# Moving the shift of the caches from the projection stage to the feed-forward stage

### What does this kernel compute?

```python
# the projection, and the mixers that use its columns
h = x * (1.0 + sc_m) + sh_m
q_a, kvc, kvs, kvw, g_a, p_b, q_c, k_c, v_c, g_mrg = _split(h @ lp['w_in'], IN_SPLITS)
...
# the caches of the sample group: the old rows move up by the 4 new ones, and are outputs
kvw_full = jnp.concatenate([past['nsa_win'], kvw], axis=3)
new['nsa_win'] = kvw_full[:, :, :, -n_pref_w:]
...
kv_full = jnp.concatenate([buf, kv_g], axis=3)          # buf: (8, 2, 4, 128 | 512 | 2048, 64)
new['dil%d' % gidx] = kv_full[:, :, :, -n_pref:]
...
# the feed-forward, the last stage
hf = x * (1.0 + sc_f) + sh_f
f_gate, f_up = jnp.split(hf @ lp['w_ffn1'], 2, axis=-1)
f = (jax.nn.silu(f_gate) * f_up) @ lp['w_ffn2']
x = layer_norm(DEEPNORM_ALPHA * x + g_f * f, lp['ln2_g'], lp['ln2_b'])
```

### What does the change do?

The copies no longer stand in the projection's GpSimd program. The same 92 transfers are issued on the same queue in the feed-forward: the first 61 as pieces 1 to 43 of the first product are done, and the other 31 as pieces 45 to 56 are done, behind GpSimd's work on the residual rows in program order. `m["copied"]` is awaited at the end of the program in both.

```diff
@@ projection
-def shift_caches(eng, proj, a, copied):
-    pieces = cache_pieces(a)
-    first, last = 15, len(proj.tiles) - 2
-    for i, (dst, src) in enumerate(pieces):
-        n = first + i * (last - first) // len(pieces)
-        yield proj.at(n)
-        eng.wait_ge(proj.done, 2 * n)
-        eng.dma_start(dst, src).then_inc(copied, 16)
...
             @block.gpsimd
             def _(pool):
-                weave(mix.pool(pool), shift_caches(pool, proj, a, m["copied"]))
+                weave(mix.pool(pool))
@@ trunk, GpSimd's program
                 pool.wait_ge(xout, 16 * 5)
+                pieces = cache_pieces(a)
+                early = 2 * len(pieces) // 3
+
+                def copy(n, first, last, n0, n1):
+                    pool.wait_ge(wdone, n)
+                    for dst, src in pieces[first + (n - n0) * (last - first) // (n1 - n0):first + (n + 1 - n0) * (last - first) // (n1 - n0)]:
+                        pool.dma_start(dst, src).then_inc(m["copied"], 16)
+
+                for n in range(1, N1):
+                    copy(n, 0, early, 1, N1)
                 pool.wait_ge(wdone, N1)
...
                 for e in range(5):
                     pool.wait_ge(yx, e + 1)
                     pool.tensor_tensor(y[0:tok(e), e, :], y[0:tok(e), e, :], rowb[0:tok(e)], ALU.add).then_inc(ydone, 1)
+                for n in range(N1 + 1, LAST - 3):
+                    copy(n, early, len(pieces), N1 + 1, LAST - 3)
```

### Where does the old version spend its time?

One profiled execution on the slowest core, in us unless ns is written; L12 is line 12 of the kernel. 1 busy time (PEld: TensorE's weight loads), 2 busy tenths in 40 slices (PEclk: granted clock), 3 DMA queues, 4 the chain that ended last, 5 costly groups with the idle time before them and its releaser, 6 DMA issues. The chain is left out here.

```text
span 2006.5 us, 38598 instructions
## 1 busy us (share of the span) xinstructions
PE 1747.3 (87%) x16126; PEld 1523.4 (76%) x16126; DVE 1089.9 (54%) x1843; ACT 564.1 (28%) x1198; POOL 425.2 (21%) x525
## 2 busy tenths in 40 slices
PE   4998798988999877987788799777799999999998
PEld 1998788877888777987777445455597899999776
DVE  3123666777666315676566455455387544444456
ACT  1225332332212212332222465522363400000000
POOL 0001900000001304221111368844300000000500
PEclk7999989998999997988898899878899999999999
DMA  6537764452545738765665651187675233223322
GB/s 236 143 120 204 194 204 130 133 171 91 171 128 190 259 121 291 196 202 155 162 144 122 248 208 42 53 270 265 246 223 176 78 92 94 86 85 116 108 95 76
DMA packets 299299, 317.58 MB, mean 158 GB/s; under 512 B 108245, under 2 KB 250989, under 8 KB 293750
## 3 DMA queue, kind: packets, MB, share of 16 engines
q1 hardware_dynamic: 269878, 183.18, 30.6%
q0 software_dynamic: 29248, 131.93, 20.1%
HBM read 287.56 MB, written 79.71 MB: 183 GB/s over the span
## 5 line engine op out<-in xcount | busy, mean ns | idle before, releaser
L302 PE MATMUL inp_acc<-hh,inp_wh 128*128 128x272 f32 (+1 forms) x1072 | 342.2, 319 | 33.1 <-DVE inp_wl L274 18.4
L302 PE MATMUL inp_acc<-hh,inp_wl 128*128 128x272 f32 (+1 forms) x1072 | 316.0, 295 | 0.0
L302 PE MATMUL inp_acc<-hl,inp_wh 128*128 128x272 f32 (+1 forms) x1072 | 315.6, 294 | 0.0
L302 PEld LDWEIGHTS inp_acc<-hh,inp_wh 128*128 128x128 f32 (+1 forms) x1072 | 207.6, 194 | 55.0 <-issue 28.4
L274 DVE TENSOR_TENSOR inp_wl<-inp_w,inp_wh 128x1024 fp32r<-128x1024 f32 (+1 forms) x67 | 81.2, 1212 | 247.9 <-ACT inp_wh L454 247.5
L302 PEld LDWEIGHTS inp_acc<-hl,inp_wh 128*128 128x128 f32 (+1 forms) x1072 | 208.4, 194 | 3.4 <-issue 3.1
L302 PEld LDWEIGHTS inp_acc<-hh,inp_wl 128*128 128x128 f32 (+1 forms) x1072 | 207.3, 193 | 0.4
L564 POOL DMA_DIRECT2D out_dram<-in_cache_dil_dram x84 | 43.0, 515 | 529.4 <-PE inp_acc L302 508.9
L1405 PE MATMUL cmp_pH<-cmp_RTh,cmp_w1h 128*128 128x256 f32 (+1 forms) x512 | 151.4, 296 | 0.0
L1405 PE MATMUL cmp_pH<-cmp_RTl,cmp_w1h 128*128 128x256 f32 (+1 forms) x512 | 148.2, 289 | 0.0
L1405 PE MATMUL cmp_pH<-cmp_RTh,cmp_w1l 128*128 128x256 f32 (+1 forms) x512 | 147.8, 289 | 0.0
(11 more groups left out here) (564 smaller groups left out, 3845.7 us busy)
## 6 DMA issues: line engine op xcount, KB each, us to landing
inp_w<-in_w_in_dram SPq DMA_DIRECT2D x66, 512.0 KB, 6.0
trk_w<-in_w_ffn_dram SPq DMA_DIRECT2D x66, 512.0 KB, 3.9
out_dram<-in_cache_dil_dram POOLq DMA_DIRECT2D x64, 511.0 KB, 5.5
sdi_kv<-in_cache_dil_dram SPq DMA_DIRECT2D x192, 86.0 KB
ringA<-in_w_ada_dram SPq DMA_DIRECT2D x16, 1024.0 KB, 7.9
PT<-inp_o SPq DMA_DIRECT2D x58, 272.0 KB, 3.9
ada_wada<-in_w_ada_dram SPq DMA_DIRECT2D x8, 1024.0 KB, 17.6
out_dram<-in_cache_dil_dram POOLq DMA_DIRECT2D x16, 508.0 KB, 8.0
```

The lines of the kernel that those rows point to most:

```text
L302: i = pe.matmul(out, l, r, start=(first and n == 0), stop=(last and n == 2))
```

### How fast was the old version?

| what | value |
|---|---|
| median of 3 runs | 2013.41 us (2001.12 to 2014.81) |
| the profiled execution's own time | 2008.34 us |
| its span | 2006.5 us |
| PE busy | 1747.3 us (87%) |
| DVE busy | 1089.9 us (54%) |
| POOL busy | 425.2 us (21%) |
| granted TensorE clock, mean | 0.938 |
| HBM read and written | 287.56 MB and 79.71 MB |
| copies issued (all 92) | between 162.1 and 722.6 us of the span |

### What did the forecast say?

The prediction took TensorE to set the pace. From 2013.4 us it subtracted 4 us for the mixer and GpSimd and added 3 us of stall, giving about 2012 us, no change, range 1995 to 2036 us.

### Did it help?

The kernel now needs 1.4% more time.

The changed kernel is slower: 2037.86 us as the median of 10 runs (2029.26 to 2044.67), beside 2013.20 us for the kernel before (10 runs, 2001.12 to 2016.94). The ratio is 1.0135, with a 95% interval of 1.0108 to 1.0162. The profiled execution took 2033.34 us, with a span of 2031.5 us, 25.0 us over the span before.

What follows compares the result with a forecast made beforehand.

Steps and rivals of the forecast that it cites:

- The projection gains nothing from shorter weight loads: Projection: moving 92 copies (47 MB) out removes contention but hardly a wait; shorter weight landings gain nothing.
- 4 us to the mixer's small transfers and GpSimd's freer program: Mixer's small dependent transfers and GpSimd's program, which no longer stops for the projection: 4 us gained.
- The first product has room for 61 copies: Feed-forward's first product: 61 copies (31 MB) over 43 weight pieces, loads three pieces ahead; no wait expected.
- The slack of a load in the second product, put at 5.3 us: Second product: load needed about two pieces later, 11.1 - 3.9 - about 1.9 us of splitting leaves some 5.3 us.
- Some loads will land after 9 us and more; I put 3 us of TensorE stall for it: Second product: 31 late copies (15.8 MB) beside the weight loads delay some loads, costing 3 us of TensorE stall.
- the 13 copies that it expected in one burst: Second product: GpSimd's additions end near 1905 us, so about 13 copies come at once.
- a way to slower: Loads sharing engines with the burst land in 12 us for a dozen pieces, 2 to 3 us stall each: about 2038 us.
- argument from 322 against 297 GB/s: Second product: copies at 237 GB/s plus 85 GB/s there make 322, above the 297 GB/s of the fullest stretch.

Runs made afterwards that it cites:

- run 52: Not a label: 52 counts packets. The run meant: changed kernel, late copies on ScalarE's queue, 4 rows outermost; 2081.07 us (long runs) or 2090.24 us (short), which one unstated.

### Why was the prediction wrong?

The prediction was no change, 2012 us within 1995 to 2036 us; the kernel took 2037.9 us, beside 2013.2 us. The main cause: in the feed-forward's second product 31 copies, 20 of them in one burst, ran on the DMA engines together with the weight loads, and five loads in a row took 13.6 to 23.2 us where they had taken about 3.9; TensorE waited 23.6 us for what hung on them. With all 92 copies in the first product the kernel took 2009.3 us beside 2013.8, so nothing else in the change costs time.

- **The projection gains nothing from shorter weight loads: right.** Its weights landed in 4.2 us in place of 6.0, and the wait before its first matmuls stayed at 33 us. The prediction gave 4 us to the mixer's small transfers and GpSimd's freer program. The feed-forward's second product began about 1.4 us earlier in the profiled execution; the kernel with all copies in the first product, which has this gain and no loss, was 4.6 us faster than the kernel before, with an interval of its ratio, 0.9954 to 1.0002, that just holds 1. So the 4 us are possible and not shown.
- **The first product has room for 61 copies: right.** TensorE was busy 306.25 us of 310 before and after. Even with all copies there, and a load of 12.9 us, it waited for no load.
- **The slack of a load in the second product, put at 5.3 us: a little low.** The first slow load was 19.4 - 3.9 = 15.5 us late and TensorE waited 8.85 us for it, so the slack was 6.7 us. The prediction took a piece every 5.56 us, a mean that includes the quick loads at the end; in this stretch a piece takes 6.3 us.
- **"Some loads will land after 9 us and more; I put 3 us of TensorE stall for it": the step that failed.** The stall was 23.6 us, not 3. The prediction saw that a burst was coming and that the DMA engines would be full, and then set the stall at 3 us without working it out. Its own figures had a price: the 13 copies that it expected in one burst are 6.6 MB, at 297 GB/s some 22 us of backlog, so a load in the midst of it can be far more than 5.3 us late, and what is beyond is stall. The burst was 20 copies, some 34 us of backlog; GpSimd's additions had ended at 1899 us in the kernel before already, not near 1905. The prediction named a way to slower, at 2038 us with a chance of 0.2. That its time was met is luck: it was made of a dozen stalls of 2 to 3 us, and there were three, of 8.9, 1.3 and 13.4 us.
- **A wait lengthened by VectorE's order.** The fourth slow load took 17.5 us; its split was done at about 1949.0 us, and TensorE went on at 1953.5. The operations that free the accumulators stood behind that split in VectorE's program and took the other 4.5 us of the 13.4.
- **A reason that was not seen: the packets of the copies.** The prediction counted bytes per second only. On an engine that both use, the copies' queue and the loads' took turns packet by packet: in 23 us of one run 52 packets of copies and 52 of loads began on the four shared engines. A copy's packet of 65,024 bytes holds its engine for 2.40 us, and a load has 16 packets on each engine. Issued from ScalarE, each group behind its own piece, the copies cost nothing measurable as packets of 8,128 bytes over up to 16 engines (2013.4 us beside 2014.8), and 73 us as packets of 65,024 bytes on four (2090.2 us beside 2017.2). On GpSimd's queue with the pile-up, TensorE's waits were 14.3 us with the short packets and 22.3 us with the long ones. The prediction's argument from 322 against 297 GB/s was not the reason: it took the copies over 67 us, but the pieces they are paced by take 81, and paced copies beside the loads moved at most 274 GB/s.

The loss thus has two contributors that don't simply add: the pile-up behind GpSimd's additions, and long packets of copies in turns with the short ones of the loads. Taking the pile-up away in part (copies spread among the additions) left 9.4 us of waits, shortening the packets of the dil1 and win copies alone left 14.3 us, and both together, with the change of queue that the clean spacing needed, left 4.2 us of waits and no difference in time. Clean spacing on GpSimd's queue with long packets wasn't tried. Spread over all 16 engines didn't help by itself: 31 copies of 16 packets of 32,704 bytes each, in the same pile-up, took 2034.6 us.

### What carries over to other kernels?

Background copies are free only where the loads beside them have slack for a whole backlog: here a stage whose loads run three pieces ahead took 92 copies for nothing, and the next one, with 6.7 us of slack, lost 24 us to 31 of them. Look at what stands ahead of the copies in their queue's program, since a pacing wait that is already met when the queue gets to it paces nothing. Read the packets of a copy from the trace, since the runs that the program names may be joined. For a DRAM-to-DRAM copy beside loads, 16 cuts as the outermost dimension, so that neighbouring runs don't lie end to end, gave short packets and up to 16 engines here; with 4 rows outermost the same bytes held up every load while most of the DMA engines were idle.

### What did the hardware show that was not expected?

- The order of two loops in a copy's access pattern, 4 x 16 or 16 x 4 runs of 8,128 bytes, moved the kernel from 2013.4 to 2090.2 us on ScalarE's queue, and the longest timed landing of a load beside it from 9.0 to 52.9 us. With the 4 rows outermost the 16 runs of a row, which lie end to end, went as two packets of 65,024 bytes, so 4 x 16 runs of 8,128 bytes and 4 x 4 of 32,512 were the same transfer (52.9 and 52.7 us).
- Two queues on one DMA engine took turns packet by packet whatever their length: from 1949 to 1972 us four engines began 52 packets of copies, 36 of them of 65,024 bytes and 2.40 us, and 52 of loads, of at most 2,048 bytes and 0.08 us.
- A gap costs more than its length. After the wait of 8.85 us the clock was granted at 0.50 from 1920 to 1925 us, that is 1.2 GHz, and the matmuls that followed took 0.63 us in place of 0.40, until 1925.8 us.
- VectorE's split of a weight piece took up to 3.3 us in place of 1.23 while GpSimd's additions ran, and 4.76 us where the additions were moved to. In the two kernels where late loads kept VectorE idle meanwhile, no split took over 1.23 us.
